# A two-layer decoder trunk: the pooled branch's running sums one width at a time, its product and weights five gates later

### Which function is being tuned?

```python
# each layer
y_a = mla_branch(...)                 # softmax attention, 8 heads
y_b = gla_branch(...)                 # linear attention with a decay, chunked
y_c = pool_branch(u_pool, w_pool, pool_scale)
merged = sum(sigmoid(gate_logits) * (ys @ w_branch))   # 12 blocks of gate weights
x = x + merged @ w_out

def pool_branch(u, w_pool, pool_scale):     # windows (2, 4, 8, 16), 128 channels each
    for gi, w in enumerate(POOL_WINDOWS):
        c = cumsum(u)[:, :, gi]
        mean = (c - shifted(c, w)) / minimum(t1, w)
        outs.append(mean - u[:, :, gi])
    return einsum('bsgc,gcd->bsgd', outs, w_pool) * pool_scale
```

### Which lines change?

The running sums are done for one width after another: window g follows level 3 + g of the decay on GpSimd, each with its own adds, the ramp, the scaling and the subtraction. The product of the pooled branch stands after gate 9 and not after gate 4, its two banks stand later in the rotation, its weights are loaded after those of gate 7 and not of gate 4, and ScalarE takes the result out after gate 9, ahead of `y_high(0)`. The clearing of `attn` keeps its place ahead of level 3.

```diff
 LOADS = (["va", "vb", "cq", "ckv", "gq", "gk", "uq", "oga", "ukv", "ogb", "ua", "ub"]
-         + [f"g{i}" for i in range(5)] + ["pool"] + [f"g{i}" for i in range(5, 12)]
+         + [f"g{i}" for i in range(8)] + ["pool"] + [f"g{i}" for i in range(8, 12)]
...
-               "o1", "pt4", "pt5", "s6", "s7", "o2", "pt6", "pt7", "pl0", "pl1"]
+               "o1", "pt4", "pt5", "s6", "s7", "o2", "pt6", "pt7"]
             + [f"v{v}c{c}" for v in (0, 1) for c in range(2)] + ["o3"]
-            + [f"v{v}c{c}" for v in range(2, LEVELS + 1) for c in range(2)] + ["go0", "go1"]
+            + [f"v{v}c{c}" for v in range(2, LEVELS) for c in range(2)] + ["pl0", "pl1"]
+            + [f"v{LEVELS}c{c}" for c in range(2)] + ["go0", "go1"]
...
                 turn(6), turn(7)
-
-                s = weights(L, "pool")
-                pe.wait_ge(sem("pooled"), NG * (L + 1))
-                for i in range(2):
...
                 gate(9)
+
+                s = weights(L, "pool")
+                pe.wait_ge(sem("pooled"), NG * (L + 1))
+                for i in range(2):
+                    bank, full = begin(L, f"pl{i}")
+                    for j in range(2):
+                        g = 2 * i + j
+                        mm = pe.matmul(bank[:, j * T:(j + 1) * T], ring[:, s, g * P:(g + 1) * P], u[:, g, PADW:PADW + T],
+                                       start=True, stop=True)
+                    mm.then_inc(full, 1)
                 gate(10, {1: lambda: near(8)})
...
                 decayed(1), decayed(2)
...
-                step(pool.tensor_tensor(pwa[:, :, 1:W], u[:, :, 1:W], u[:, :, 0:W - 1], ADD))
-                step(pool.tensor_tensor(pwb[:, 1:, 3:W], pwa[:, 1:, 3:W], pwa[:, 1:, 1:W - 2], ADD))
-                step(pool.tensor_tensor(pwa[:, 2:, 7:W], pwb[:, 2:, 7:W], pwb[:, 2:, 3:W - 4], ADD))
-                step(pool.tensor_tensor(pwb[:, 3, 15:W], pwa[:, 3, 15:W], pwa[:, 3, 7:W - 8], ADD))
-                for g, w in enumerate(WINDOWS):
...
                 pool.memset(attn[:, :, :], 0.0).then_inc(sem("attn_clear"), 1)
+                W = PADW + T
+
+                def window(g):
...
+                    a, b, r = pwa[:, g, :], pwb[:, g, :], 1
+                    src, win = u[:, g, :], a
+                    for _ in range(g + 1):
+                        step(pool.tensor_tensor(win[:, 2 * r - 1:W], src[:, 2 * r - 1:W], src[:, r - 1:W - r], ADD))
+                        src, win, r = win, (b if win is a else a), 2 * r
+                    step(pool.tensor_tensor(src[:, PADW:2 * PADW], src[:, PADW:2 * PADW], winf[:, g, :], MUL))
+                    step(pool.tensor_scalar(src[:, PADW:W], src[:, PADW:W], 1.0 / WINDOWS[g], None, MUL))
+                    pool.tensor_tensor(u[:, g, PADW:W], src[:, PADW:W], u[:, g, PADW:W], SUB).then_inc(sem("pooled"), 1)
+
                 for v in range(3, LEVELS + 1):
                     decayed(v)
+                    if v < 3 + NG:
+                        window(v - 3)
...
-                gate(4), values(2), turned(6), turned(7), pool_out(0), pool_out(1), gate(5), values(3)
-                gate(6, 5), gate(7, 6), gate(8, 7), y_high(0), gate(9, 8), gate(10)
+                gate(4), values(2), turned(6), turned(7), gate(5), values(3)
+                gate(6, 5), gate(7, 6), gate(8, 7), gate(9, 8), pool_out(0), pool_out(1), y_high(0), gate(10)
```

More of the change, by code:

```diff
@@ L931, in mixer @@
                 turn(6), turn(7)
-                s = weights(L, "pool")
-                pe.wait_ge(sem("pooled"), NG * (L + 1))
-                for i in range(2):
-                    bank, full = begin(L, f"pl{i}")
-                    for j in range(2):
-                        g = 2 * i + j
-                        mm = pe.matmul(bank[:, j * T:(j + 1) * T], ring[:, s, g * P:(g + 1) * P], u[:, g, PADW:PADW + T],
-                                       start=True, stop=True)
-                    mm.then_inc(full, 1)
                 gate(5)
@@ L1406, in _ @@
                 pool.memset(attn[:, :, :], 0.0).then_inc(sem("attn_clear"), 1)
+                W = PADW + T
+                def window(g):
+                    if L == 0:
+                        pool.wait_ge(sem("windows"), 1)
+                    a, b, r = pwa[:, g, :], pwb[:, g, :], 1
[6 more added lines that the diff above has]
+                    pool.tensor_tensor(u[:, g, PADW:W], src[:, PADW:W], u[:, g, PADW:W], SUB).then_inc(sem("pooled"), 1)
                 for v in range(3, LEVELS + 1):
                     decayed(v)
+                    if v < 3 + NG:
+                        window(v - 3)
             _, f, _, n = use(DEPTH - 1, "pl1")
```

### What did one profiled run look like?

How to read it: one execution, slowest core, us unless ns; L and a number is a source line. 1 busy time by engine, 2 the same in 40 slices (tenths; PEclk the granted TensorE clock), 3 DMA queues, 4 the chain that set the end, 5 groups by cost and what they waited for, 6 DMA issues and landing times.

```text
span 1093.5 us, 17054 instructions
## 1 busy us (share of the span) xinstructions
PE 1077.9 (99%) x6583; PEld 927.5 (85%) x6583; DVE 834.2 (76%) x1159; ACT 680.6 (62%) x966; POOL 73.3 (7%) x119
## 2 busy tenths in 40 slices
PE   9999999999999999999999999999999999999997
PEld 6979888889999998979788877888888888888885
DVE  5678766986555557567966787899899898989896
ACT  5676756455344534657665646876767677777763
POOL 5002430000000000000612000000000000000000
PEclk9999999999999999999999999999999999999999
DMA  9553444567456445355354546899999899999992
GB/s 281 166 164 116 153 156 155 161 240 267 149 173 225 159 169 162 107 155 179 101 166 143 177 163 238 264 356 324 336 330 373 293 359 326 383 325 363 344 351 104
DMA packets 147703, 250.21 MB, mean 229 GB/s; under 512 B 5198, under 2 KB 108708, under 8 KB 147620
## 3 DMA queue, kind: packets, MB, share of 16 engines
q1 hardware_dynamic: 145840, 246.89, 66.3%
q10 hardware_dynamic: 1780, 2.19, 0.6%
HBM read 248.02 MB, written 1.05 MB: 228 GB/s over the span
## 4 chain that ended last, share of the span: by engine, by line
PE 89%; DVE 7%; DMA 1%; ACT 1%; issue 1%; DVEq 0%; ACTq 0%
PE PS L689 27%; PE PS L1229 11%; PE PS L1230 11%; PE PS L1231 11%; PE PS L1027 6%; PE PS L1028 6%; PE PS L1026 6%; PE PS L787 2%; DVE m_lo L1983 2%; PE PS L713 2%; PE PS L887 1%; DMA ring<-in_w_exp_up_dram 1%; PE PS L1178 1%; PE PS L1166 1%; DVE scr L2265 1%
## 5 line engine op out<-in xcount | busy, mean ns | idle before, releaser
L446 DVE TENSOR_TENSOR w_lo<-ring,w_hi 128x1536 fp32r<-128x1536 f32 (+1 forms) x192 | 311.0, 1632 | 97.6 <-ACT w_hi L437 97.3
L437 ACT ACTIVATE w_hi<-ring 128x1536 fp32r<-128x1536 f32 (+1 forms) x192 | 264.6, 1387 | 121.8 <-PE PS L1028 71.8
L1983 DVE TENSOR_TENSOR m_lo<-ring,m_hi 128x512 fp32r<-128x512 f32 (+2 forms) x256 | 183.5, 745 | 68.5 <-ACT m_hi L1456 66.3
L1456 ACT ACTIVATE m_hi<-ring 128x512 fp32r<-128x512 f32 (+2 forms) x256 | 157.7, 631 | 122.5 <-PE PS L689 121.1
L689 PE MATMUL PS<-m_hi,h_hi 128*128 128x512 f32 (+2 forms) x352 | 125.7, 357 | 0.7 <-DVE m_lo L1983 0.7
L1229 PE MATMUL PS<-w_hi,hTe 128*96 128x384 f32 (+1 forms) x384 | 125.1, 326 | 0.0
L1230 PE MATMUL PS<-w_hi,hTe 128*96 128x384 f32 (+1 forms) x384 | 123.9, 323 | 0.0
L1231 PE MATMUL PS<-w_lo,hTe 128*96 128x384 f32 (+1 forms) x384 | 123.7, 322 | 0.0
L689 PE MATMUL PS<-m_hi,h_lo 128*128 128x512 f32 (+2 forms) x352 | 120.6, 343 | 0.0
L689 PE MATMUL PS<-m_lo,h_hi 128*128 128x512 f32 (+2 forms) x352 | 120.5, 342 | 0.0
L1026 PE MATMUL PS<-h_hi,w_hi 128*128 128x256 f32 x352 | 99.9, 284 | 0.0
(11 more groups left out here) (351 smaller groups left out, 2207.6 us busy)
## 6 DMA issues: line engine op xcount, KB each, us to landing
ring<-in_w_in_dram SPq DMA_DIRECT2D x39, 1024.0 KB, 5.2
ring<-in_w_exp_gate_dram SPq DMA_DIRECT2D x24, 1536.0 KB, 7.9
ring<-in_w_exp_up_dram SPq DMA_DIRECT2D x24, 1536.0 KB, 9.9
ring<-in_w_exp_down_dram SPq DMA_DIRECT2D x24, 1536.0 KB, 8.9
ring<-in_w_branch_dram SPq DMA_DIRECT2D x12, 1024.0 KB, 5.1
ring<-in_w_ffn_gate_dram SPq DMA_DIRECT2D x6, 1536.0 KB, 6.9
ring<-in_w_ffn_up_dram SPq DMA_DIRECT2D x6, 1536.0 KB, 6.6
ring<-in_w_ffn_down_dram SPq DMA_DIRECT2D x6, 1536.0 KB, 6.5
```

Source lines behind the costliest of these rows:

```text
L437: act.activation(split_parts(u, j)[0], ring[:, i % NSLOT, w0:w0 + words], ACT.Copy)\
L446: dve.tensor_tensor(lo, ring[:, (j // 2) % NSLOT, w0:w0 + words], hi.bitcast(F32), SUB).then_inc(sem(f"lo_ready{b}"), 1)
L1456: act.activation(hi, raw, ACT.Copy).then_inc(sem("m_hi_ready"), 1)
L1983: dve.tensor_tensor(lo, raw, hi.bitcast(F32), SUB).then_inc(sem("m_lo_ready"), 1)
```

### How fast was the old version?

| | before |
|---|---|
| time, median of 3 | 1094.86 us |
| the profiled execution's own time | 1095.56 us |
| its span | 1093.5 us |
| PE busy | 1077.9 us (99%) |
| DVE busy | 834.2 us (76%) |
| ACT busy | 680.6 us (62%) |
| POOL busy | 73.3 us (7%), 119 instructions |
| granted TensorE clock | 0.998 |

### What happened to the run time?

New time over old: 1.0134, so slower.

The changed kernel takes 1109.34 us, the median of 4 runs (1107.99 to 1110.35), against 1094.8 us of the kernel before beside it (1094.3 to 1095.23). The ratio is 1.0134, with a 95% interval of 1.0122 to 1.0146: it is slower by 14.5 us. The profiled execution took 1109.42 us, with a span of 1107.3 us, 13.8 us above the 1093.5 us of before.

The account below looks back on a forecast made before the run. TensorE, busy for 99% of the span, was taken to bound the kernel. 1094.9 us plus 12.8 us of waits for level 7 in both layers, less 2.5 us gained by breaking up the burst, gave 1105 us, range 1099 to 1109.

Parts of the forecast that it names:

- TensorE waits about 6.4 us in each layer: Before near(7), the level product's second half: GpSimd needs 21.3 us but has 14.8, so TensorE waits, 12.8 us in both layers.
- The gates after it already run at TensorE's own pace: Gates after the wait for level 7: already paced by TensorE, so nothing gives the lost 12.8 us back.
- The whole gain at 2.5 us: Softmax waits of 1.1 us in layer 1 and late gate-weight pieces: breaking up the running sums gains 2.5 us, both layers.
- Its weights can come three transfers later: Pooled branch: its product is moved, not removed, and its weights can load three transfers later without TensorE noticing; no cost.
- The way to a gain that the forecast named: Windows faster away from VectorE's busy stretch, levels in time: kernel near 1092.5 us; chance of faster by over 0.2%: 0.1.

### Why the sum fell short: the wait was right, the clock after it was left out

**The main cause.** The changed kernel is 14.5 us slower because GpSimd now does the running sums of widths 4, 8 and 16 between the levels of the decay, on the path to a level that TensorE needs at once. TensorE stands idle for 6.41 us in layer 0 and 6.42 us in layer 1, in front of the second half of the product after gate 8, and its granted clock falls meanwhile, so that the gate behind the wait is slow too. With the sums back in one go ahead of level 3, and all else as changed, the kernel took 1093.29 us against 1094.11 us before the change; the changed kernel took 1109.34 us against 1094.8 us. With only the sum of width 16 moved behind level 7 it took 1095.98 us.

**"TensorE waits about 6.4 us in each layer": right.** The forecast gave GpSimd 21.3 us of work from the start of level 4 to the end of level 7, and 14.8 us until TensorE comes for level 7. The work took 21.4 us, and TensorE came after 15.0 (575.76 to 590.78). That the difference is so exact is partly luck, as the parts were each a little off and nearly cancelled: the windows took 3.4, 5.2 and 6.3 us where 3.9, 4.9 and 5.6 were forecast, and the four levels 6.5 us where 6.9 were. By the starts an add took 0.7 us in the first of these windows and 1.0 to 1.2 us in the other two, where the forecast counted further adds at 1.0 and 0.7 us. The Trainium skill, on its page "Perfetto Trace Analysis", section "GPSIMD Engine Instruction", says to time GpSimd by the spacing of the starts and not by the reported durations. The trace bears that out: the reported durations add up to 20.8 us, and by the starts the stretch is 21.4 us.

**"The gates after it already run at TensorE's own pace": the step that failed.** The forecast meant it as a reason that nothing of the wait is given back. It took for granted that the pace stays the same after an idle stretch of 6.4 us. It did not. In the trace the clock was 1.00 up to 594 us, 0.81 in the stretch from 594 to 596 us with TensorE idle since 590.8, and 0.50 from 596 to 602 us; the matmuls of gate 9 started 0.43 us apart and not 0.23. From the second half of the level product to the product of the linear attention's output the changed kernel took 16.52 us in layer 0 (167.04 to 183.56) and 16.46 in layer 1 (597.20 to 613.66). Before it took 13.0 us in layer 0 (its pair of products starts at 161.38, the first half takes 1.04, and the attention's output starts at 175.41) and as much in layer 1. The pooled product, moved into that stretch, adds 1.73 us (by the starts, 175.50 to the gate's second matmul at 177.46, less one spacing of 0.23), which makes 14.7. So the stretch is longer by 1.8 us in layer 0 and 1.7 in layer 1. That is the clock's cost net of what the wait gave back, for instance the 0.2 us that TensorE waited for a piece of gate 10 before the change and no longer does. With zeros multiplied in the wait, so that the level came no sooner but TensorE was idle for 2.0 us and not 6.4, the kernel took 1105.58 us, and gate 9 in layer 0 was 2.25 us shorter. That shows that TensorE's idleness, not the lateness of the level, bears this term.

The Trainium skill states on its page "TensorE: Matmul & The Clock Gate", in the section "Part 1: The HAM clock gate", that the array runs at 1.2 GHz when idle or cold and at 2.4 GHz when kept busy. The rows agree, at 0.50 and 1.00 of the granted clock, and by this rule the forecast should have had a third term, for the slow matmuls.

**"The whole gain at 2.5 us": right in kind, a little too large.** The forecast expected that VectorE is less held up once GpSimd no longer does all the sums in one burst, and that TensorE then waits less. Measured by the starts of the same products the gain is 0.1 us in layer 0 and 1.95 us in layer 1, where two waits for the softmax, 1.1 us together, vanished. A wait of 0.3 us for a piece of a gate vanished there too; the other half microsecond has no wait of its own in the profile. That the burst made the waits is shown by the run with the burst back: 1.0 us of them returned. VectorE's rests (`m_lo`) of the same four pieces in layer 1, before and then in the changed kernel:

```profile
525.46 7.04 DVE L1983 TENSOR_TENSOR m_lo<-ring,m_hi 128x512 fp32r<-128x512 f32 x4
```

```profile
533.56 2.43 DVE L1986 TENSOR_TENSOR m_lo<-ring,m_hi 128x512 fp32r<-128x512 f32 x3
536.14 0.69 DVE L1986 TENSOR_TENSOR m_lo<-ring,m_hi 128x512 fp32r<-128x512 f32 x1 [0.15 <-ACT m_hi L1459]
```

The Trainium skill's page "SBUF — State Buffer", section "SBUF: two separate sides", says that a VectorE operation with two inputs from SBUF and a GpSimd operation that reads SBUF exclude each other from a shared port pair. The rows fit that: the four rests took 7.04 us beside the burst and 2.43 and 0.69 us without it, and 7.05 us in the run with the burst back. No run here separates the port from other ways in which the two engines may meet.

**"Its weights can come three transfers later": right.** The product of the pooled branch and its weights come later, and TensorE does not notice. The transfers stand at 0 GB/s for a while ahead of the late product, also in the run with the sums in one go, and that run lost nothing (1093.29 us against 1094.11).

**The sum.** Two waits of 6.4 us, clock terms of 1.8 and 1.7 us, less 2.05 us: 14.3 us. Measured: 14.5 us in the medians, 13.8 us in the profiled spans. The forecast had 12.8 less 2.5, 1105 us, with an upper bound of 1109; the two clock terms that it lacked, 3.5 us together, and a gain 0.45 us smaller than forecast put the measured 1109.34 us just beyond it. The way to a gain that the forecast named, single windows so quick that the levels still arrive in time, did not come about: the three windows together took 14.9 us, and 14.4 were forecast.

### What carries over to other kernels?

Here an engine with a busy share of 7% sat on the critical path for 21 us in each layer: before work is put into its gaps, lay the stretch between the release of its buffer and the next need of its result beside everything it must do in it. Here that stretch was 15.0 us, the levels took 6.5 of it, and 14.9 us of windows were put between them. Work belongs behind the last urgent result, as the window moved behind level 7 shows (1095.98 instead of 1109.34 us), and a wait of TensorE that is long enough to lower its clock is to be priced with the slow matmuls behind it, here 1.8 us on top of 6.4.

### What did the runs show of the hardware that was not expected?

- The granted clock fell in a wait of 6.4 us and came back only some 5 us after the work had resumed (597.2 to 602.2 us), at a cost of 2.25 us in gate 9 of layer 0. With the sum of width 16 moved behind level 7 TensorE waited 1.1 and 0.8 us in each layer, and the clock was 1.00 in every stretch of 5 us from 580 to 600 us.
- With 4.5 us of multiplications of zeros put into the wait, 2.0 us of idleness were left, and both outcomes showed: the clock stayed at 1.00 in layer 0, and in layer 1 it fell after TensorE had resumed and was 0.66 over 5 us. One run of that kernel took 1103.68 us with a mean clock of 0.999, the other three 1105.43 to 1105.9 us with 0.997. What decides between the two is open.
